# The start of a two-block transformer kernel: fewer idle products, row copies one pair ahead, and the first tile's products moved

## The chip, the cores and the metric

The kernel runs on one core of a Trainium2 chip. The metric is the device time of one execution in microseconds (us); smaller is better. Engines: TensorE (PE; its weight loads are listed apart as PEld), VectorE (DVE), ScalarE (ACT), GpSimd (POOL) and SyncE (SP), which issues nearly all DMA transfers.

## The reference, cut to what matters

Two blocks run one after the other on 256 tokens of width 1024. The first begins with an adaptive modulation, and only this beginning is touched:

```python
cs = jax.nn.silu(c)                        # c: (1, 1024)
for i in range(2):
    mod = cs @ ada_w[i] + ada_b[i]         # ada_w[i]: (1024, 3072)
    shift, scale, gate = jnp.split(mod, 3, axis=-1)
    h = x * (1.0 + scale[:, None, :]) + shift[:, None, :]
    y = moba_branch(h, ...) if i == 0 else gdn_branch(h, ...)
    x = layer_norm(alpha * x + gate[:, None, :] * y, ln_g[i], ln_b[i])
```

moba_branch starts with h @ w_in (1024 x 4096). Behind these two layers stands a second block with a linear-recurrence mixer, two kinds of attention and a gated feed-forward part; nothing of it changes.

## The kernel before, in words

Activations lie transposed, as eight channel tiles of 128 x 256 (channels by tokens). Every large product is computed with three products of reduced-precision float32: weights and inputs are each split into a high part (ScalarE, `w_hi`, `in_hi`) and the remainder (VectorE, `w_lo`, `in_lo`), and TensorE adds high by high, high by low and low by high. Weights come in pairs of units, 1 MB per transfer, into the four slots of `raw`; a unit is 128 outputs by 1024 inputs, and four units (0 to 3) are held split at a time.

The beginning works as follows. The shift and scale of layer 0 need 8 MB of modulation weights. They are loaded as eight pairs of 1 MB, pair p holding what channel tile p needs, into regions of SBUF that are still free (`load_ada`, L313). SyncE's order of issue is: parameters, pair 0, the first four projection units (two transfers), x, pair 1, then pairs 2 to 7, each behind a landing two places before it, then two transfers of `mixed` (projection units alternating with further modulation weights). Further `mixed` transfers (L297) wait for VectorE's count `lo_done`, which in this stage VectorE raises by two at the head of each round k of its loop (L1722).

For each pair p there is this chain:

1. `ada_products(p)` (L546, products at L554): TensorE multiplies cs by the pair's 256 columns, eight products in four column groups of the array.
2. `copy_rows(p)` (L1164, copy at L1169): ScalarE copies the rows from PSUM to SBUF.
3. `ada_columns(p)` (L558, L564): TensorE turns the rows to columns, two products.
4. VectorE adds the bias (L1724) and computes h of tile p (L1729).
5. ScalarE writes `in_hi` of tile p (L1178) and scales x_t (L1179); VectorE writes `in_lo` (L1732).
6. `start_tile(p)` (L568): TensorE adds tile p's part to units 0, 1 and 2, nine products (L573, L574, L577).

Each engine runs its instructions in the written order, with semaphores between engines. ScalarE's loop had, for each k: `copy_rows(k)`, wait for h of tile k, `in_hi`, scaling of x_t. TensorE's order was: pair 0's products and columns, 20 products whose result nobody reads (L585), pair 1's products, `start_tile(0)`, pair 1's columns, and then for p from 2: products, `start_tile(p - 2)` (from p = 3), columns. After the last two tiles come `unit(3)` and the projection loop (both through L387), in which VectorE also accumulates the rest of the modulation (L1743).

Of the kernel before, what the change touches and what calls it, by code (L numbers as in the profile page):

```python
# [38 lines left out]
KT = D // P  # L39
S = 256  # L40
# [6 lines left out]
FT = FF // P  # L47
UNIT = 8
FFN_IN = FT - KT
WARM = 20  # L50
MEM_IN = FT - KT
GROUP = 4
PAIR = 2
# [66 lines left out]
def _program(nc, io, ctx):  # L120
    def sb(name, shape, dt=F32):
        return ctx.enter_context(nc.sbuf_tensor(name, shape, dt))
# [16 lines left out]
    shared, start = {}, {}  # L139
# [9 lines left out]
    def sem(name):  # L149
        name = shared.get(name, name)  # L150
        if name not in sems:
            sems[name] = ctx.enter_context(nc.semaphore(name))
        return sems[name]

    def after(name, n):

        return sem(name), n + start.get(name, 0)
# [26 lines left out]
    cs_wide = sb("cs_wide", [P, KT, 32])[:]  # L184
# [7 lines left out]
    ps = ctx.enter_context(nc.psum_tensor("ps", [P, 8, 512], F32))  # L192
# [76 lines left out]
    def half(bank, k):  # L269
        return ps[:, bank, k * S:(k + 1) * S]  # L270

    def flat(t):
        return t.rearrange("p a b -> p (a b)")
# [105 lines left out]
    def _(pe):  # L379
# [166 lines left out]
        def ada_products(p):  # L546

            g = p + ADA_FIRST // PAIR
            pe.wait_ge(sem(f"slot_in{g % RAW}"), 16 * (g // RAW + 1))
            if p >= 2:  # L550
                pe.wait_ge(sem("ada_copied"), p - 1)
            for k in range(KT):
                q = 32 * (k % 4)
                mm = pe.matmul(ps[q:q + 32, 4 + p % 2, 0:S], cs_wide[:, k, :], ada_in[p][:, k * S:(k + 1) * S],  # L554
                               start=(k < 4), stop=(k >= 4))
            mm.then_inc(sem("ada_rows"), 1)

        def ada_columns(p):  # L558

            pe.wait_ge(sem("ada_copied"), p + 1)  # L560
            if p >= 2:
                pe.wait_ge(sem("mod_tile"), p - 1)
            for c in range(2):
                mm = pe.matmul(ps[:, 6 + p % 2, c:c + 1], ada_rows[p % 2][:, c * P:(c + 1) * P], one,  # L564
                               start=True, stop=True)
            mm.then_inc(sem("ada_columns"), 1)

        def start_tile(k):  # L568

            last = k == KT - 1  # L570
            pe.wait_ge(*after("in0_hi", k + 1))
            for u in range(3):
                pe.matmul(half(u, 0), w_hi[:, u, k * P:(k + 1) * P], in_hi[:, k, :], start=(k == 0), stop=False)  # L573
                pe.matmul(half(u, 0), w_lo[:, u, k * P:(k + 1) * P], in_hi[:, k, :], start=False, stop=False)  # L574
            pe.wait_ge(*after("in0_lo", k + 1))
            for u in range(3):
                mm = pe.matmul(half(u, 0), w_hi[:, u, k * P:(k + 1) * P], in_lo[:, k, :], start=False, stop=last)  # L577
                if last:
                    mm.then_inc(unit_done, 1)

        pe.wait_ge(sem("cs_wide"), 1)
        ada_products(0)
        ada_columns(0)
        for _ in range(WARM):
            pe.matmul(ps[0:32, 7, S:2 * S], cs_wide[:, 0, :], flat(cs_wide), start=True, stop=True)  # L585
        ada_products(1)
        pe.wait_ge(lo_done, 3)
        start_tile(0)
        ada_columns(1)
        for p in range(2, KT):  # L590
            ada_products(p)
            if p >= 3:
                start_tile(p - 2)
            ada_columns(p)
        start_tile(KT - 2)
        start_tile(KT - 1)
# [186 lines left out]
        for h in range(HEADS):  # L783
            if h % 4 == 0:
                pe.wait_ge(*after("gdn_qsq", h // 4 + 1))
            mm = pe.matmul(half(7, h // 4)[0:4, :], pick(h % 4, 4), qsq[h // 4][:, h % 4, :],
                           start=(h % 4 == 0), stop=(h % 4 == 3))
# [65 lines left out]
        for s in range(2):  # L853
            pe.wait_ge(*after("gdn_ps", 4 + s + 1))
            pe.wait_ge(*after("gdn_tt", 2 + s + 1))
            for m, n in mats(s):
                mm = pe.matmul(ps[0:C, 3 + 2 * s, n * C:(n + 1) * C], pm[C:P, m, :], tt_full[C:P, m, C:P],
                               start=True, stop=True)
# [44 lines left out]
        for s in range(2):  # L903
            pe.wait_ge(*after("gdn_rms", s + 1))
            for q in range(4):
                sel = ident[0:4, q:q + 1].to_broadcast([4, P])
                mm = pe.matmul(half((0, 1, 6, 7)[2 * s + q // 2], q % 2), sel, rows[0:4, (5, 3)[s], :],
                               start=True, stop=True)
# [67 lines left out]
        for h in range(4):  # L976
# [18 lines left out]
            for kt in range(2):  # L995
                mm = pe.matmul(half(7, 0), ml_vnat[:, kt, h * P:(h + 1) * P], pt["ml"][:, kt, :],
                               start=(kt == 0), stop=(kt == 1))
# [26 lines left out]
        for i in range(3):  # L1024
            for u in range(GROUP):
                n = first + GROUP * i + u
# [17 lines left out]
        for n in range(2):  # L1044
            for t in range(2):
                mm = pe.matmul(ps[:, 5, 2 * n + t:2 * n + t + 1], stat[:, n, t * P:(t + 1) * P], ident[:, 0:1],  # L1046
                               start=True, stop=True)
# [3 lines left out]
        for n in range(KT):  # L1051
            pe.wait_ge(*after("x_seed", n + 1))
            for t in range(2):
                pe.matmul(ps[:, 4 + 2 * t + n // 4, (n % 4) * P:(n % 4 + 1) * P], x_t[:, n, t * P:(t + 1) * P], ident,  # L1054
                          start=(n % 4 == 0), stop=False)
# [31 lines left out]
    def _(act):  # L1087
# [76 lines left out]
        def copy_rows(k):  # L1164

            act.wait_ge(sem("ada_rows"), k + 1)
            if k >= 2:
                act.wait_ge(sem("ada_columns"), k - 1)
            act.copy(ada_rows[k % 2], half(4 + k % 2, 0)).then_inc(sem("ada_copied"), 1)  # L1169
# [2 lines left out]
        for n in range(GROUP):  # L1172
            high("moba_in", n)
        for k in range(KT):
            if k:
                copy_rows(k)
            act.wait_ge(*after("h0", k + 1))
            act.copy(in_hi[:, k, :], first_h[:, k, :]).then_inc(sem("in0_hi"), 1)  # L1178
            act.activation(x_t[:, k, :], x_t[:, k, :], ACT.Copy, scale=ALPHA).then_inc(sem("x_alpha"), 1)  # L1179
# [188 lines left out]
        for g in range(4):  # L1368
# [4 lines left out]
            if g >= 2:  # L1373
                act.wait_ge(*after("gdn_gq", 4))
                act.wait_ge(*after("gdn_aqk", 2))
                n = g - 2
# [1158 lines left out]
```

## Time and profile before

| what | value |
|---|---|
| runs | 896.71, 898.83, 901.34 us, median 898.83 |
| the profiled execution | 899.2 us, of which 897.4 lie between its first and its last instruction (the span) |
| mean granted TensorE clock | 0.977 of full speed |
| busy share of the span | PE 96%, PEld 88%, DVE 68%, ACT 54%, POOL 6% |
| moved by DMA | 153.86 MB, mean 171 GB/s |

A busy share is an average over many stages. Matmuls are pipelined and their ends are modelled, so TensorE can show as busy while it does not run at its peak; the start of the next instruction is the better mark. Times inside the span are counted from its first instruction.

### The profile page before, as it was taken

The page shows a single profiled execution, that of the slowest core. Times are in us where ns is not written, and L with a number is a line of the kernel's source. Part 1 is how long each engine was busy: PE and PEld are TensorE (multiplying, and loading weights), DVE is VectorE, ACT ScalarE, POOL GpSimd, SP SyncE. Part 2 cuts the span into 40 slices and gives each one's busy share as a digit, 9 for nine tenths or more (in the row PEclk, how much of TensorE's full clock was granted, in tenths as well). Part 3 has the DMA queues.
Part 4 walks back from the last instruction along what each step waited for, and adds up shares of the span by engine and source line. Part 5 has one row for each costly group of instructions (what it writes and reads, how often), then busy time and mean ns, then how long its engine had stood idle before and what let it go on. Part 6 is the DMA issues. An engine that isn't in the chain of part 4 may idle for free. (4 is left out here: it accounts for less than half of the span.)

```text
span 897.4 us, 17672 instructions
## 1 busy us (share of the span) xinstructions
PE 860.0 (96%) x6592; PEld 789.9 (88%) x6592; DVE 614.1 (68%) x1071; ACT 480.7 (54%) x880; POOL 55.8 (6%) x55
## 2 busy tenths in 40 slices
PE   6999998989999999999999989999999999999997
PEld 3799977979998698998999778889999999999885
DVE  3397864778887854676786856646587788788643
ACT  3344564566684643567566435555745644455534
POOL 0000000300001100220000013200001021000000
PEclk9999999989998979999999999999999999999999
DMA  9889961504552421244454334343364455455531
GB/s 378 333 328 386 367 242 47 188 8 166 187 193 104 176 108 49 95 141 141 146 184 147 135 118 165 141 142 123 118 222 158 157 188 192 162 176 179 196 125 47
DMA packets 22013, 153.86 MB, mean 171 GB/s; under 512 B 2496, under 2 KB 2752, under 8 KB 3904
## 3 DMA queue, kind: packets, MB, share of 16 engines
q1 hardware_dynamic: 21168, 149.88, 46.1%
q0 software_dynamic: 784, 3.15, 1.0%
q8 instruction: 41, 0.67, 0.3%
q14 instruction: 20, 0.16, 0.1%
HBM read 151.97 MB, written 1.05 MB: 171 GB/s over the span
## 5 line engine op out<-in xcount | busy, mean ns | idle before, releaser
L1666 DVE TENSOR_TENSOR w_lo<-raw,w_hi 128x1024 fp32r<-128x1024 f32 x230 | 284.2, 1241 | 108.1 <-ACT w_hi L1106 107.3
L1106 ACT CAST w_hi<-raw 128x1024 fp32r<-128x1024 f32 (+1 forms) x230 | 239.8, 1050 | 174.7 <-PE ps L387 64.4
L387 PE MATMUL ps<-in_hi,w_hi 128*128 128x256 f32 x1192 | 172.9, 288 | 3.5 <-DVE w_lo L1666 2.2
L387 PE MATMUL ps<-in_lo,w_hi 128*128 128x256 f32 x1192 | 167.3, 283 | 0.0
L387 PE MATMUL ps<-in_hi,w_lo 128*128 128x256 f32 x1192 | 167.2, 283 | 0.0
L387 PEld LDWEIGHTS ps<-in_hi,w_hi 128*128 128x128 f32 x1192 | 154.5, 192 | 9.7 <-issue 4.7
L387 PEld LDWEIGHTS ps<-in_hi,w_lo 128*128 128x128 f32 x1192 | 153.8, 192 | 0.0
L387 PEld LDWEIGHTS ps<-in_lo,w_hi 128*128 128x128 f32 x1192 | 153.7, 192 | 0.0
L421 PE MATMUL ps<-in_hi,w_hi 128*128 128x256 f32 x140 | 38.4, 309 | 4.1 <-ACT in_hi L1260 3.1
L1888 DVE SCALAR_TENSOR_TENSOR proj<-work,params,proj 128x256 f32 (+1 forms) x72 | 34.7, 482 | 9.5 <-ACT proj L1267 3.3
L421 PE MATMUL ps<-in_hi,w_lo 128*128 128x256 f32 x140 | 36.9, 298 | 0.0
L1066 PE MATMUL ps<-w_hi,in_hi 128*128 128x512 f32 x88 | 34.2, 389 | 0.0
L1066 PE MATMUL ps<-w_hi,in_lo 128*128 128x512 f32 x88 | 34.2, 389 | 0.0
L1066 PE MATMUL ps<-w_lo,in_hi 128*128 128x512 f32 x88 | 34.2, 389 | 0.0
L1743 DVE SCALAR_TENSOR_TENSOR work<-raw,cs,work 128x1024 f32 x24 | 30.8, 1285 | 4.8 <-DVE w_lo L1666 2.0
L421 PEld LDWEIGHTS ps<-in_hi,w_hi 128*128 128x128 f32 x140 | 29.2, 209 | 4.8 <-issue 3.5
L481 PE MATMUL ps<-w_hi,in_hi 128*128 128x512 f32 x80 | 32.3, 403 | 0.0
L1562 ACT ACTIVATE proj<-ps,params 128x256 f32<-128x256 f32 x24 | 11.4, 473 | 38.8 <-PE ps L387 38.8
L481 PE MATMUL ps<-w_hi,in_lo 128*128 128x512 f32 x80 | 31.2, 390 | 0.0
L481 PE MATMUL ps<-w_lo,in_hi 128*128 128x512 f32 x80 | 31.2, 390 | 0.0
L421 PEld LDWEIGHTS ps<-in_hi,w_lo 128*128 128x128 f32 x140 | 29.2, 209 | 0.1
L2291 DVE SCALAR_TENSOR_TENSOR work<-work,params 128x256 f32<-128x256 f32 x44 | 21.3, 484 | 6.4 <-DVE work L2288 1.2
(399 smaller groups left out, 1283.4 us busy)
## 6 DMA issues: line engine op xcount, KB each, us to landing
raw<-in_mixed SPq DMA_DIRECT2D x24, 1024.0 KB, 7.1
raw<-in_ffn_up SPq DMA_DIRECT2D x22, 1024.0 KB, 4.8
raw<-in_gdn_in SPq DMA_DIRECT2D x16, 1024.0 KB, 4.8
raw<-in_w_in SPq DMA_DIRECT2D x16, 1024.0 KB, 4.8
raw<-in_merge SPq DMA_DIRECT2D x12, 1024.0 KB, 4.8
raw<-in_ffn_down SPq DMA_DIRECT2D x11, 1024.0 KB, 4.7
raw<-in_branch SPq DMA_DIRECT2D x6, 1024.0 KB, 4.9
raw<-in_moba_out SPq DMA_DIRECT2D x4, 1024.0 KB, 6.9
```

Source lines behind the costliest of these rows:

```text
L387: mm = pe.matmul(half(u, 0), w[:, u, k * P:(k + 1) * P], a[:, base + k, :], start=(n == 0 and k == 0), stop=(n == 2 and k == UNIT - 1))
L421: pe.matmul(half(u, 0), w[:, u, k * P:(k + 1) * P], in_hi[:, base + k, :], start=(k == 0 and n == 0), stop=False)
L481: mm = pe.matmul(ps[:, bank + t, :], a[:, base + k, t * P:(t + 1) * P], w[:, j, cols], start=(k == 0 and m == 0), stop=(k == KT - 1 and m ...
L1066: mm = pe.matmul(ps[:, 4 + 2 * t + c, :], a[:, k, t * P:(t + 1) * P], w[:, u, cols], start=False, stop=(k == FT - 1 and w is w_lo))
L1106: act.copy(w_hi[:, u, :], src).then_inc(hi_done, 1)
L1562: act.activation(proj[:, n, :], half(n % GROUP, 0), ACT.Identity, bias=param("merge_b", n)).then_inc(taken, 1)
L1666: dve.tensor_tensor(w_lo[:, u, :], src, w_hi[:, u, :].bitcast(F32), ALU.subtract).then_inc(lo_done, 1)
L1743: dve.scalar_tensor_tensor(a, unit_at(r, i, 8), cs[:, bass.ds((i % 2) * GROUP + u, 1)], a, ALU.mult, ALU.add).then_inc(lo_done, 1)
L1888: ins = dve.scalar_tensor_tensor(tile, cin[u][:, tap:tap + S].rearrange("p (a b) -> p a b", a=1), params[:, bass.ds(i * GROUP + (PCOL["gdn ...
L2291: dve.scalar_tensor_tensor(conved, cin[m][:, t:t + S], tap(t), conved, ALU.mult, ALU.add).then_inc(sem("ffn_conv"), 1)
```

## The change

Three edits. The idle products fall from 20 to 5 behind pair 0, and two more are put behind pair 1's products. On TensorE `ada_columns(1)` and `ada_products(2)` now come ahead of `start_tile(0)`. On ScalarE `copy_rows(k + 1)` stands ahead of the wait for h of tile k.

```diff
-WARM = 20
+WARM = 5
...
         pe.wait_ge(sem("cs_wide"), 1)
+        def warm(n):
+            for _ in range(n):
+                pe.matmul(ps[0:32, 7, S:2 * S], cs_wide[:, 0, :], flat(cs_wide), start=True, stop=True)
+
         ada_products(0)
         ada_columns(0)
-        for _ in range(WARM):
-            pe.matmul(ps[0:32, 7, S:2 * S], cs_wide[:, 0, :], flat(cs_wide), start=True, stop=True)
+        warm(WARM)
         ada_products(1)
+        warm(2)
+        ada_columns(1)
+        ada_products(2)
         pe.wait_ge(lo_done, 3)
         start_tile(0)
-        ada_columns(1)
-        for p in range(2, KT):
+        ada_columns(2)
+        for p in range(3, KT):
             ada_products(p)
-            if p >= 3:
-                start_tile(p - 2)
+            start_tile(p - 2)
             ada_columns(p)
...
         for k in range(KT):
-            if k:
-                copy_rows(k)
+            if k + 1 < KT:
+                copy_rows(k + 1)
             act.wait_ge(*after("h0", k + 1))
```

## Rows read from the trace of the kernel before

**Rows 1.** Stretches: us, PE, PEld, DVE, ACT, POOL busy, PEclk, DMA share, GB/s.

```profile
25.00:30.00 5.00, 4.80 (x41) 3.86 (x45) 1.60 (x6) 1.13 (x4) 0.00 (x0) 0.71 1.03 423
...
45.00:50.00 5.00, 5.00 (x44) 5.00 (x44) 4.46 (x5) 1.86 (x4) 0.00 (x0) 1.00 0.37 103
...
75.00:80.00 5.00, 5.00 (x44) 5.00 (x44) 4.50 (x5) 2.64 (x4) 0.00 (x0) 1.00 1.01 356
```

**Rows 2.** Order of time, SyncE's issues: start, us, queue, line, operation.

```profile
16.12 0.33 SPq L318 DMA_DIRECT2D core_b<-in_ada_first  x1
...
28.54 0.33 SPq L328 DMA_DIRECT2D raw<-in_mixed  x1
...
36.49 0.35 SPq L297 DMA_DIRECT2D raw<-in_mixed  x1
...
39.10 0.34 SPq L297 DMA_DIRECT2D raw<-in_mixed  x1
...
47.16 2.91 SPq L297 DMA_DIRECT2D raw<-in_mixed  x2
```

**Rows 3.** Waits of SyncE, 0 to 36 us: us in total, times, longest.

```profile
SPq L323 <- DMA work<-in_ada_first: 4.1, 1, 4.1
```

**Rows 4.** Order of time, TensorE, 5 to 27 us (idle before, in brackets).

```profile
6.23 1.93 PE L554 MATMUL ps<-work,cs_wide 128*32 128x256 f32 x16 [6.23 <-DMA work<-in_ada_first]
8.71 1.01 PE L564 MATMUL ps<-small,work 128*128 128x1 f32 x4 [0.54 <-ACT work L1169]
9.65 10.48 PE L585 MATMUL ps<-cs_wide 128*32 128x256 f32 x39
...
20.00 1.21 PE L554 MATMUL ps<-work,cs_wide 128*32 128x256 f32 x13
...
22.73 1.07 PE L554 MATMUL ps<-memkv,cs_wide 128*32 128x256 f32 x16
25.20 0.61 PE L564 MATMUL ps<-small,work 128*128 128x1 f32 x4 [1.39 <-ACT work L1169]
25.73 1.07 PE L554 MATMUL ps<-core_a,cs_wide 128*32 128x256 f32 x16
```

**Rows 5.** Order of time, TensorE, 32 to 43 us.

```profile
35.08 1.07 PE L554 MATMUL ps<-proj,cs_wide 128*32 128x256 f32 x16
36.08 0.38 PE L573 MATMUL ps<-in_hi,w_hi 128*128 128x256 f32 x1
...
37.26 0.50 PE L564 MATMUL ps<-small,work 128*128 128x1 f32 x4
37.69 1.07 PE L554 MATMUL ps<-proj,cs_wide 128*32 128x256 f32 x16
...
39.86 0.50 PE L564 MATMUL ps<-small,work 128*128 128x1 f32 x4
...
42.68 0.52 PE L387 MATMUL ps<-in_hi,w_hi 128*128 128x256 f32 x3
```

**Rows 6.** Stretches of half a microsecond, columns as in rows 1.

```profile
27.00:27.50 0.50, 0.50 (x5) 0.50 (x5) 0.35 (x1) 0.47 (x2) 0.00 (x0) 0.64 0.99 410
...
30.50:31.00 0.50, 0.50 (x9) 0.12 (x2) 0.39 (x1) 0.25 (x1) 0.00 (x0) 0.95 1.01 426
```

**Rows 7.** Order of time, TensorE, 60 to 130 us.

```profile
86.31 1.22 PE L387 MATMUL ps<-in_hi,w_hi 128*128 128x256 f32 x8 [0.29 <-DVE w_lo L1666]
```

**Rows 8.** Order of time, weight loads of the idle products, 9.5 to 20 us.

```profile
13.06 0.18 PEld L585 LDWEIGHTS ps<-cs_wide 128*32 128x32 f32 x1 [0.25 <-issue]
13.49 6.37 PEld L585 LDWEIGHTS ps<-cs_wide 128*32 128x32 f32 x30 [0.25 <-issue]
```

**Rows 9.** Order of time, ScalarE, around the rows of pair 2.

```profile
24.16 0.40 ACT L1178 CAST in_hi<-proj 128x256 fp32r<-128x256 f32 x1 [2.49 <-DVE proj L1729]
...
24.79 0.35 ACT L1169 COPY work<-ps 128x256 f32<-128x256 f32 x1
```

**Rows 10.** Stretch of the longest low clock, columns as in rows 1.

```profile
324.00:338.00 14.00, 13.34 (x136) 13.19 (x137) 7.12 (x11) 4.32 (x9) 0.70 (x1) 0.51 0.43 152
```

## The prediction

> **What bounds the kernel now.** I read the page first (TensorE busy 96% of the span, VectorE 68%, ScalarE 54%), then, because the diff touches only the beginning, the view by stretches, the order of time of each engine over the first 50 us, and SyncE's issues. In the stretches the reader is to see that there are two regimes. Until about 36 us the DMA engines are full: 1.03 of their share, 423 GB/s [rows 1]. What they bring is two pairs of projection weights, x and the eight modulation pairs, 1 MB each. After that they fall idle for a while (0.37 at 45 to 50 us) and are full again at 75 to 80 us [rows 1].
>
> SyncE's issues give the landings of the modulation pairs, because each issue there comes behind the landing two places before it. The issue at 16.12 had waited 4.1 us for pair 1 [rows 2, 3], so pair 1 is there at 16.1. The issue at 28.54 stands behind pair 6 [rows 2]; five pairs in 12.42 us are 2.48 us each, so pairs 2 to 7 land at 18.6, 21.1, 23.6, 26.0, 28.5 and 31.0.
>
> TensorE's order of time shows how late it is against that. Its products of pair 0 run at 6.23, as that pair lands. At 9.65 come the twenty idle products, 10.48 us of them, and the products of pair 1 start only as they end, at 19.97: 3.9 us after the pair landed [rows 4]. Pair 2 starts at 22.73 (4.1 late), pair 3 at 25.73 (4.6 late) [rows 4], pair 7 at 37.69 (6.7 late) [rows 5]. So in the second half of this stage TensorE, not DMA, sets the pace, and its lag is made of four pieces: the idle products; a gap of 1.39 us at 25.20, in which ada_columns(2) waits for ScalarE's copy [rows 4]; a stretch at half clock from 27.1 to 30.6 [rows 6]; and a period of 2.60 us (35.08 to 37.69 [rows 5]) against 2.48 for a landing. The stage ends at 42.68, where unit(3) starts [rows 5]. From there TensorE runs without a break to 86.31, where one wait of 0.29 us is seen [rows 7].
>
> **What each step costs at full clock.** From the products of pair 6 on [rows 5]: products 35.08 to 36.08, 1.00 us; one start_tile 36.08 to 37.26, 1.17; the two column products 37.26 to 37.69, 0.43; from ada_columns(7) to unit(3), with the last two tiles in it, 39.86 to 42.68, 2.82. At half clock the products take 1.93 and the columns 0.94 (8.71 to 9.65) [rows 4]. One idle product is two passes; a pass starts every 0.425 us until 13.49 and every 0.2125 us afterwards (thirty in 6.37 us) [rows 8].
>
> **Twenty idle products become five.** Ten passes from 9.65 take 4.25 us and end at 13.9. Pair 1 comes at 16.1, so TensorE is idle for 2.2 us and the products of pair 1 start at 16.15 in place of 19.97: 3.82 us earlier. The removed work costs nothing else, as nobody reads its result. What it did do is hold the clock, and that is the unknown of this change.
>
> **The clock.** Before, it rose at 13.49, with an unbroken run from 9.65 behind it [rows 4, 8]; it fell at 27.1, after the gap that ends at 25.20; it rose again at 30.6, with an unbroken run since 25.20 behind it [rows 4, 6]. In the new order the run that begins at 16.15 has the idle 2.2 us ahead of it, longer than the gap that came before the fall at 27.1. So I take TensorE to be at 1.2 GHz from 16.15 on, for as long as in these two cases: 3.84 or 5.4 us, until 20.0 or 21.6; I take 20.8. Half of that stretch is lost: 2.3 us (1.9 to 2.7). The bounds beyond that are no loss, if the clock of 13.49 outlives the gap, and a clock that stays down, both below as rivals.
>
> The Trainium skill (TensorE: Matmul & The Clock Gate, section HAM oscillation — how this bites in real kernels) tells of a loop whose bursts of matmuls are shorter than the DMA wait between them, so that each burst starts at the low clock. It speaks against this change, which opens such a wait ahead of pair 1; if it held for every pair the sum would be that of the third rival below. The fall at 27.1 behind a gap is the same behaviour [rows 4, 6].
>
> **The moves.** Two more idle products stand behind those of pair 1. They cover ScalarE's copy of pair 1 (0.35 us [rows 9] and some 0.2 of signals) with 0.85 us at full clock or 1.70 at half, so they cost up to 1.1 us over a bare wait; they are in the sum. start_tile(0) goes behind the products of pair 2; there it covers the copy of pair 2 with 1.17 us, and the wait of 1.39 (TensorE idle 23.7 to 25.2 [rows 4]) is gone.
>
> On ScalarE copy_rows(k+1) now stands ahead of in_hi(k). Before, the copy of pair 2 at 24.79 stood behind in_hi(1) at 24.16 and the scaling of x_t, and these behind VectorE [rows 9]. The new order makes in_hi(k) and, behind it, VectorE's in_lo(k) and all of VectorE's next round wait for the products of pair k+1: in_hi is done about 0.9 us and in_lo about 1.5 us after those products end (copy 0.35, cast 0.40 [rows 9], subtraction as long, signals). Their reader, start_tile(k), comes 2.60 us after that end, as the next start_tile, columns and products run first. So 1.1 us or more of cover is left; without it each tile would cost the missing part, up to eight times. No DMA is issued by any moved step. VectorE's count that frees SyncE's next loads (issued at 36.49 and 39.10 before [rows 2]) now also stands behind the copy: with the products of pairs 6 and 7 ending at about 32.1 and 34.7, it comes at 33.6 and 36.2, 2.9 us earlier than before though the end of the stage moves by 3.9. The missing 1 us has cover: the next issue is only at 47.16 [rows 2], and both transfers have long landed by then.
>
> **The sum.** From 16.15: products of seven pairs 7.00, six start_tile 7.02, six columns 2.58, two idle products 0.85, the end 2.82: 20.27 us at full clock, plus 2.3 for the low stretch: unit(3) starts at 38.7 in place of 42.68, a gain of 3.9 (3.5 to 4.4 by the bounds of the low stretch). By pieces it is 3.82 (start) + 1.5 (gap) + 1.55 (the low stretch at 27.1 gone: 25.73 to 42.68 is 16.95, and 15.4 by the durations above) + 0.2 (pair 1's products, partly before the clock had risen in full) − 0.85 − 2.3. No pair is waited for: products would start at 20.7, 23.3, 25.9, 28.5, 31.1 and 33.7, each 2.1 us or more behind its landing.
>
> Does the rest move along? From 42.68 on everything hangs on the end of the tiles: ScalarE's evacuation, its next casts, VectorE's parts, and through these SyncE's issue at 47.16. The DMA gap before 47.16 moves as a whole. So I let all of the 3.9 us through. The profiled execution took 899.2 us (span 897.4), 0.4 above the median of the runs shown; 899.2 − 3.9 is 895.3, and against the median 894.9 us. The low stretches further on (the longest at 324 to 338, clock 0.51 [rows 10]) can come or go when the work shifts; I give them 1.5 us both ways, no sum.
>
> **Rivals.** (1) The clock holds over the 2.2 us. For it: one fall behind one gap is all that these rows show, and the work around that gap was of other kinds. Against: that gap was the shorter of the two. Then unit(3) starts at 16.15 + 20.27 = 36.4, a gain of 6.3: 892.6 us; pairs 2 to 4 are then taken as they land.
>
> (2) The gain does not arrive. The stage behind, with DMA full and one wait at 86.31, is close to being fed too slowly [rows 1, 7]. If its transfers do not come earlier, that wait of 0.29 grows by the 3.9 and the time stays: 898.8; if they come earlier only as the two loads do (2.9), it is 895.9. Against it: DMA stands idle ahead of 47.16 and its restart hangs on TensorE.
>
> (3) Slower: the clock stays at 1.2 GHz through the stage. All 20.27 us double: unit(3) at 56.7, 14 us later, 912.8. It decides from the point at which the rise comes later than 28.7 (16.15 + 2 × 6.26); a stretch as long as the one at 324 to 338 [rows 10] would do it. Against it: at half clock a pair costs TensorE some 5.2 us and lands every 2.48, so there is no wait between the bursts, and the run that ended in the rise at 30.6 was of these same products, tiles and columns.
>
> **How the numbers follow.** Forecast 0.62: gain 2.7 to 5.0 with the later stretches, 893.8 to 896.1. Rival 1 0.13, rival 2 0.20 (894.9 to 899), rival 3 with any other loss 0.05. Range for 8 in 10: from rival 1 with some of the later stretches, 891.8, to most of rival 2, 898.2. Half a percent is 4.5 us, about what a measurement here can tell from no change (the three runs span 4.6). Above it lie rival 1 and a third of the forecast's cases: 0.34 faster; within it 0.61; slower 0.05.
>
> **What would show it.** Right: the products of pair 1 at about 16.2; ada_columns(2) without an idle time ahead of it; one low stretch that ends between 20 and 22 and no other before the stage ends; products in a period of 2.60; unit(3) near 38.7; the issue that was at 47.16 near 43.3. Wrong: TensorE waiting for in_hi or in_lo; the low clock beyond 23; or the gain at unit(3) lost by the wait that was at 86.31.

## The result and the profile after

The changed kernel takes 894.54 us in the median (893.28 to 899.82), the kernel before 897.71 (896.10 to 902.22), sixteen runs of each. The ratio is 0.9963, with a 95% interval from 0.9948 to 0.9978: 3.3 us faster (2.0 to 4.7). The forecast was 894.9 and a gain of 3.9.

The execution that was profiled happens to be the longest of the sixteen (899.82 us, span 898.0, mean clock 0.973), so its page must not be read as the typical case. The order of time of TensorE at the start of the changed kernel answers to [rows 4] and [rows 5]:

```profile
9.79 4.46 PE L584 MATMUL ps<-cs_wide 128*32 128x256 f32 x10
16.24 1.07 PE L554 MATMUL ps<-work,cs_wide 128*32 128x256 f32 x16 [1.98 <-DMA work<-in_ada_first]
17.13 1.51 PE L584 MATMUL ps<-cs_wide 128*32 128x256 f32 x4
18.57 1.02 PE L564 MATMUL ps<-small,work 128*128 128x1 f32 x4
19.51 1.93 PE L554 MATMUL ps<-memkv,cs_wide 128*32 128x256 f32 x16
...
23.46 0.85 PE L564 MATMUL ps<-small,work 128*128 128x1 f32 x4
24.24 1.93 PE L554 MATMUL ps<-core_a,cs_wide 128*32 128x256 f32 x16
...
28.44 1.07 PE L554 MATMUL ps<-core_b,cs_wide 128*32 128x256 f32 x16
...
31.04 1.07 PE L554 MATMUL ps<-proj,cs_wide 128*32 128x256 f32 x16
...
33.65 1.07 PE L554 MATMUL ps<-proj,cs_wide 128*32 128x256 f32 x16
...
41.23 1.12 PE L387 MATMUL ps<-in_hi,w_hi 128*128 128x256 f32 x8
```

The ten passes of the five idle products (9.79) are done at 14.26, the engine is idle for 1.98 us, and the products of pair 1 start as the pair lands, at 16.24; before, the first of them came at 19.76. They run at full clock, 1.07 us, although the ten passes ran at 1.2 GHz to their end (4.46 us for ten): the clock had risen only as they ended. The products of pairs 2 and 3 take 1.93: these are at 1.2 GHz again. No wait stands ahead of the columns of pair 2 (23.46). From 28.44 on the period is 2.60 as before, and unit(3) comes at 41.23 in place of 42.68 [rows 5]. The stretches show the clock (columns as in [rows 1]):

```profile
15.00:20.00 5.00, 3.76 (x32) 2.12 (x36) 1.01 (x4) 0.99 (x3) 2.60 (x1) 0.75 1.01 424
20.00:25.00 5.00, 5.00 (x37) 3.58 (x33) 1.23 (x4) 0.99 (x3) 0.06 (x1) 0.50 1.02 424
25.00:30.00 5.00, 5.00 (x45) 3.50 (x38) 1.00 (x3) 1.42 (x5) 0.00 (x0) 0.72 1.01 418
...
172.00:180.00 8.00, 7.78 (x41) 6.77 (x39) 3.83 (x9) 3.24 (x10) 0.37 (x1) 0.79 0.40 142
180.00:190.00 10.00, 6.89 (x46) 6.84 (x47) 7.14 (x21) 7.16 (x17) 0.00 (x0) 0.83 0.01 2
```

A mean of 0.75 in five microseconds means that half of them were at half clock: 2.5, 5.0 and 2.8 us, 10.3 us in all. A pair takes 4.73 us there (19.51 to 24.24) in place of 2.60, so 0.45 of the stretch was lost, 4.6 us. In this execution the stage therefore won only 1.45 us. The same reading of the stretch at 172 shows 3.4 us of low clock; the kernel before was at 1.00 there and low in the next one (0.66), where TensorE has nothing to do for 3 of the 10 us:

```profile
172.00:180.00 8.00, 7.63 (x51) 7.03 (x50) 4.01 (x10) 4.32 (x11) 0.95 (x1) 1.00 0.50 183
180.00:190.00 10.00, 6.89 (x42) 6.84 (x42) 8.05 (x24) 6.78 (x16) 0.00 (x0) 0.66 0.01 2
```

Matched instruction by instruction, the profile after is 0.78 us ahead of the one before up to 177 us, 0.91 behind it at 180 and 0.60 behind at the end. Before that, one step more was lost, at the single wait of the projection stage, which answers to [rows 7]:

```profile
85.53 1.21 PE L387 MATMUL ps<-in_hi,w_hi 128*128 128x256 f32 x8 [0.94 <-DVE w_lo L1671]
```

It is 0.94 in place of 0.29. So this execution is 0.6 us longer than the profiled one of before, while the median gains 3.3. What the change does must be told from the start of unit(3), called the stage end below, over several executions, and from the timed runs.

### The profile page after: what moved, and what is told of

It reads as the page before. It is cut to its first block and busy times, and to the rows that moved or that the text cites. A ratio compares the mean times of both kernels' runs of the same rounds, so it can differ in the third digit from the quotient of the medians.

```text
span 898.0 us, 17620 instructions
## 1 busy us (share of the span) xinstructions
PE 859.2 (96%) x6566; PEld 789.5 (88%) x6566; DVE 614.5 (68%) x1071; ACT 480.8 (54%) x880; POOL 56.8 (6%) x55
```

## The experiments

Twelve runs were made in three sets. Each was timed beside the kernel before on the same chip, and each has one profile. "The whole change" is the changed kernel. The first set holds the whole change again, the first count alone, the moves alone and ten idle products; the third holds the whole change for the third time, the kernel before again, and the second figures of count alone and of ten with the small loads early; the other four are the second. The column "low clock" is the time at 1.2 GHz from 16 us to the stage end, by the granted clock; where that reads 1.00 while the products take 1.94 us (count alone the first time, no idle product) it is read from their durations.

| kernel | stage end, us | idle ahead of pair 1, us | low clock, us | wait of the projection stage, us | ratio to before, 95% interval |
|---|---|---|---|---|---|
| before | 42.68; again 42.25 | 0; 0 | 3.4; 0 | 0.29; 1.10 | 1; again 1.0000 (0.9974 to 1.0026) |
| whole change | 41.23 | 1.98 | 10.3 | 0.94 | 0.9963 (0.9948 to 0.9978) |
| again | 37.48 | 1.95 | 0 | 0.52 | 0.9962 (0.9941 to 0.9983) |
| third | 39.65 | 2.20 | 6.8 | none | 0.9948 (0.9925 to 0.9970) |
| count alone | 39.00; again 38.02 | 1.96; 2.61 | 5.9; 3.4 | 0.21; none | 0.9987 (0.9966 to 1.0008); 0.9955 (0.9930 to 0.9980) |
| moves alone | 41.12 | 0 | 0 | none | 0.9999 (0.9978 to 1.0020) |
| ScalarE's order undone | 39.58 | 2.37 | 6.8 | 0.64 | 0.9972 (0.9946 to 0.9998) |
| second idle products left out | 39.28 | 2.54 | 6.8 | 0.21 | 0.9973 (0.9949 to 0.9997) |
| no idle product | 40.21 | 6.37 | 8.9 | 0.28 | 0.9983 (0.9960 to 1.0006) |
| ten idle products | 37.48 | 0.43 | 0 | none | 0.9945 (0.9924 to 0.9967) |
| ten, small loads early | 37.38; again 37.36 | 0.40; none | 0; 0 | none; none | 0.9932 (0.9908 to 0.9956); 0.9921 (0.9892 to 0.9950) |

**The whole change again, and a third time.** The edit is none.

> The changed kernel once more, for a second profile and more times. If the long low stretch of its first profile (17.5 to 27.8 us, unit(3) at 41.23) is one draw of many, as the clock theory has it, unit(3) comes at another place here, between 37 and 41.5, and the time lies some 3 us below before (894 to 895). If that stretch belongs to the new order, unit(3) is at 41 again, and the 3 us of the timed runs must come from later work.

> The changed kernel, third profile: unit(3) between 37.4 (clock kept) and 41.3 (low for 10 us), 39.3 if the low stretch is as long as in the runs without ScalarE's move or without the second idle products (6.8 us); time 3 to 3.5 us below before.

The order of time of TensorE in the second profile:

```profile
9.74 4.47 PE L584 MATMUL ps<-cs_wide 128*32 128x256 f32 x10
16.17 1.07 PE L554 MATMUL ps<-work,cs_wide 128*32 128x256 f32 x16 [1.95 <-DMA work<-in_ada_first]
17.06 1.03 PE L584 MATMUL ps<-cs_wide 128*32 128x256 f32 x4
18.01 0.61 PE L564 MATMUL ps<-small,work 128*128 128x1 f32 x4
18.66 1.07 PE L554 MATMUL ps<-memkv,cs_wide 128*32 128x256 f32 x16
...
23.86 1.07 PE L554 MATMUL ps<-core_b,cs_wide 128*32 128x256 f32 x16
...
27.28 1.07 PE L554 MATMUL ps<-proj,cs_wide 128*32 128x256 f32 x16 [0.75 <-DMA proj<-in_ada_first]
...
37.48 1.12 PE L387 MATMUL ps<-in_hi,w_hi 128*128 128x256 f32 x8
```

Same code, same idle time ahead of pair 1, and again ten idle passes at 1.2 GHz (4.47 us). But the clock that has risen by the time pair 1 lands does not fall: every products row from there on is 1.07 us long. Pairs 2 and 5 are now taken as they land, and the stage ends at 37.48. The third profile lies between, with a low stretch of 6.8 us by its rows:

```profile
15.00:20.00 5.00, 3.85 (x28) 2.11 (x32) 0.60 (x3) 0.99 (x3) 2.60 (x1) 0.70 1.00 421
20.00:25.00 5.00, 5.00 (x45) 3.37 (x43) 1.55 (x5) 0.99 (x3) 0.05 (x1) 0.62 1.01 421
25.00:30.00 5.00, 5.00 (x62) 3.97 (x58) 1.83 (x6) 1.99 (x6) 0.00 (x0) 1.00 1.01 418
```

Low for 10.3, 0 and 6.8 us, with stage ends of 41.23, 37.48 and 39.65: 3.75 us between the extremes. At 0.45 of the stretch 10.3 us cost 4.6, and the second profile gave back 0.75 of that, waiting for pair 5. The low stretch is a draw of the execution.

**The count alone**, twice.

```diff
-WARM = 20
+WARM = 5
```

> Only the count of idle products, twenty to five; both moves undone and the two idle products behind pair 1 left out. By the pieces of the sum: 3.8 us from the earlier start of pair 1, 1.5 from the low stretch at 27 us, 0.2, less 2.3 for a new low stretch from 16: 3.2 us faster, 894.5, with the gap ahead of ada_columns(2) still there (1.4 us). If the moves carry the gain instead, no more than 1 us faster.

> The count alone once more, as its first profile (unit(3) at 39.0, 3.7 us earlier) and its times (1.2 us faster) do not agree. If the profile was a lucky draw of the clock, unit(3) is at 40 to 42 here, in some cases with the gap ahead of ada_columns(2), and the time again 1 to 2 us below before. If the times were an unlucky draw of the later stretches, unit(3) is near 39 and the time 3 us below.

The stage ends are 39.00 and 38.02, as good as those of the whole change. The clock was drawn here too. In the first profile it had not risen when pair 1 landed (products of 1.94 us at 16.20 and still 1.62 at 20.93); in the second it had, and was low again from 16.2 to 19.6. The first set of times says 1.2 us faster, the second 4.0; the intervals meet between 0.9966 and 0.9980, and the second expectation's "unlucky draw" is the likelier reading, though it isn't shown. The gap ahead of the columns of pair 2 was expected at 1.4 us and is 0.50 and 0.72. The second profile shows why. First GpSimd and VectorE there, then the same two in the kernel before:

```profile
18.18 2.66 POOL L2344 MEMSET work<- 128x3072 f32 x1 [17.72 <-PE ps L554]
```

```profile
20.41 0.16 DVE L1724 TENSOR_TENSOR mod<-ps,params 128x2 f32<-128x2 f32 x1 [4.36 <-PE ps L564]
20.61 0.41 DVE L1729 TENSOR_SCALAR proj<-x_t,mod 128x256 f32<-128x256 f32 x1
```

```profile
21.32 2.66 POOL L2344 MEMSET work<- 128x3072 f32 x1 [20.87 <-PE ps L554]
```

```profile
22.84 0.16 DVE L1724 TENSOR_TENSOR mod<-ps,params 128x2 f32<-128x2 f32 x1 [6.87 <-PE ps L564]
23.04 1.09 DVE L1729 TENSOR_SCALAR proj<-x_t,mod 128x256 f32<-128x256 f32 x1
```

Before, h of tile 1 fell inside GpSimd's memset of 2.66 us and took 1.09 us; now the memset, which waits for the products of pair 1, is nearly over, and the same operation takes 0.41. That is 0.68 us of the gap of 1.39, and the count removes it there without any move. The operation is held more than slowed. In nine of the fourteen profiles it took 1.08 to 1.28 us, and in each of them it ended 0.13 to 0.15 us after the memset, wherever it had started. VectorE's subtraction for in_lo, inside the same memset, kept its 0.43. The second profile of the whole change shows all three, with nobody waiting:

```profile
17.33 2.66 POOL L2349 MEMSET work<- 128x3072 f32 x1 [16.87 <-PE ps L554]
```

```profile
18.02 0.43 DVE L1737 TENSOR_TENSOR in_lo<-proj,in_hi 128x256 fp32r<-128x256 f32 x1 [2.85 <-ACT in_hi L1183]
...
18.86 1.28 DVE L1734 TENSOR_SCALAR proj<-x_t,mod 128x256 f32<-128x256 f32 x1
```

**The moves alone.** The whole change, with twenty idle products.

```diff
-WARM = 5
+WARM = 20
```

> Only the moves (rows one pair ahead, first tile behind pair 2, two idle products behind pair 1), with twenty idle products kept. By the pieces: pair 1 still starts at 20, the gap of 1.4 us is gone, the two idle products cost 0.85, and the low stretch at 27 us goes with the gap (1.5): 2 us faster, 895.7. If the gap was hidden by the lag behind the landings anyway, no difference.

Pair 1's products start at 20.34 and the stage ends at 41.12, 1.6 us before the first profile of before and 1.1 before the second. The time is the same, 0.9999; an interval of ±2 us doesn't exclude 1.1. The 2 us of the expectation weren't there.

**ScalarE's order undone**, in the whole change.

```diff
-            if k + 1 < KT:
-                copy_rows(k + 1)
+            if k:
+                copy_rows(k)
```

> The changed kernel with ScalarE's order of before (the rows of pair k copied behind tile k-1's cast and scaling). By the cover worked out in the prediction: with the first tile's products behind pair 2's, the copy has 1.17 us of cover, so this order costs 0 to 0.3 us at one place, ada_columns(2); unit(3) and the time are the changed kernel's. If the copies' place is what carries the gain, a gap of 1.4 us stands ahead of ada_columns(2) again and the time is 1 to 2 us longer.

No wait stands ahead of the columns of pair 2 in its trace, and the stage ends at 39.58 with 6.8 us of low clock, beside 39.65 for the whole change with the same 6.8. By these two profiles the move on ScalarE is worth nothing in the stage where the first tile's products cover the copy; the timed runs (0.9972) can't tell.

**The second idle products left out**, in the whole change.

```diff
         ada_products(1)
-        warm(2)
         ada_columns(1)
```

> The changed kernel without the two idle products behind pair 1. If they are only cover, pair 1's columns come 0.3 us earlier at full clock (0.85 less the 0.55 of the copy) and 1.2 earlier at half clock, and where the clock is up pair 2's landing hides that: 0 to 1 us faster. If they carry the clock over the wait for the copy, the low stretch behind the landing of pair 1 is longer without them, and the time is that of the changed kernel or 1 us more.

The stage ends at 39.28, again with 6.8 us of low clock; the columns of pair 1 wait 0.47 us for the copy. It is 0.4 us earlier than the third profile of the whole change, inside the expected 0 to 1 us. They are cover and cost a little; no part of theirs in the clock is to be seen in this profile.

**No idle product at all.**

```diff
-WARM = 5
+WARM = 0
...
         ada_products(1)
-        warm(2)
         ada_columns(1)
```

> The changed kernel with no idle product at all (neither the five nor the two). Clock theory: TensorE is at 1.2 GHz when pair 1 lands and the rise comes 4 to 11 us later in every execution; unit(3) at 38.5 to 41.5, never at 37.5; about 1 us slower than the changed kernel and still some 2 us faster than before. If the idle products had no part in the clock, as fast as the changed kernel or 0.5 us faster.

```profile
16.33 1.94 PE L554 MATMUL ps<-work,cs_wide 128*32 128x256 f32 x16 [6.37 <-DMA work<-in_ada_first]
18.76 1.01 PE L564 MATMUL ps<-small,work 128*128 128x1 f32 x4 [0.49 <-ACT work L1173]
19.70 1.93 PE L554 MATMUL ps<-memkv,cs_wide 128*32 128x256 f32 x16
...
24.43 1.45 PE L554 MATMUL ps<-core_a,cs_wide 128*32 128x256 f32 x16
```

Products of 1.94 and 1.93 us up to pair 2, of 1.45 across the rise in pair 3: at 1.2 GHz until about 25, and the stage end is 40.21, as expected. The time is 0.9983, one of the two least gains among the kernels with an early pair 1 (the other is the first count alone, 0.9987), and its interval takes in no change.

**Ten idle products**, in the whole change.

```diff
-WARM = 5
+WARM = 10
```

> The changed kernel with ten idle products in place of five, so that the engine is busy until about pair 1's landing at 16.2 (15.8 if the clock rises at 13.5, 18.1 if it never does). Clock theory: what keeps the changed kernel from 36.4 at unit(3) is the low stretch behind the idle 2 us; here the clock stays up through the stage, unit(3) comes at 36.5 to 38 and the time is 1.5 to 2.5 us below the changed kernel's. Feed theory: an earlier end of the stage is given back at the one wait of the next stage (86.31 us before), which grows by as much, and the time is that of the changed kernel.

```profile
9.67 5.99 PE L584 MATMUL ps<-cs_wide 128*32 128x256 f32 x20
16.09 1.07 PE L554 MATMUL ps<-work,cs_wide 128*32 128x256 f32 x16 [0.43 <-DMA work<-in_ada_first]
...
18.58 1.07 PE L554 MATMUL ps<-memkv,cs_wide 128*32 128x256 f32 x16
...
27.28 1.07 PE L554 MATMUL ps<-proj,cs_wide 128*32 128x256 f32 x16 [0.82 <-DMA proj<-in_ada_first]
```

The engine is busy until 0.43 us before pair 1 lands, and the products run at 2.4 GHz from there to the end of the stage at 37.48. The whole change needed luck for that. The ratio is 0.9945, beside 0.9962 of the whole change on the same chip: 1.5 us, within the intervals of both.

**Ten idle products and the small loads early**, twice.

```diff
-WARM = 5
+WARM = 10
...
+        sp.dma_start(consts[:], io["consts"]).then_inc(sem("consts_in"), 16)
+        sp.dma_start(gdn_wg[:], io["gdn_wg"]).then_inc(sem("gate_w_in"), 16)
+        sp.dma_start(ml_wg[:], io["ml_wg"]).then_inc(sem("gate_w_in"), 16)
         for start, stop in ((0, 3), (3, 5)):
...
-            if start == 0:
-                sp.dma_start(consts[:], io["consts"]).then_inc(sem("consts_in"), 16)
-                sp.dma_start(gdn_wg[:], io["gdn_wg"]).then_inc(sem("gate_w_in"), 16)
-                sp.dma_start(ml_wg[:], io["ml_wg"]).then_inc(sem("gate_w_in"), 16)
```

> Ten idle products, and the three small loads (constants and two gate weights, 1.28 MB, issued at 72 to 74 us in the middle of the full DMA stretch) moved ahead of the projection loop's loads, where the DMA engines fall idle at 36 us. Feed theory: the wait near 82 to 86 us comes from these 3 us of transfers; it goes (0.3 to 0.9 us) and the time is 0.5 to 1 us below that with ten idle products alone. If the wait is not theirs, or the early loads hold up the next weights, no gain, or the wait turns up at 45 us.

> Ten idle products and the early small loads, beside the changed kernel on one chip: unit(3) at 37.4 again, since nothing is left to the draw ahead of pair 1, no wait before 115 us, and 2 us below the changed kernel. If the ten products only moved the draw, unit(3) at 39 or later.

Stage ends of 37.38 and 37.36, no low stretch, and no wait between the stage end and 115 us in either profile. The ratios, 0.9932 and 0.9921, are the best of the study; the second is 2.4 us below the whole change on the same chip (0.9948), again within the intervals. What the early loads add can't be told: ten idle products alone show no wait either.

**The kernel before again.**

> The kernel of before, for a second profile. The clock theory says that its stage too is a draw, but a narrower one, as the idle products run until the clock is up in any case: unit(3) between 41 and 43.5, products of pair 1 between 19.9 and 21.6; time ratio 1.

Stage end 42.25, the gap of 1.39 us ahead of pair 2's columns as before, pair 1's products at 20.89. Here the clock rose later (the idle products took 11.14 us) and didn't fall behind the gap. Its wait in the projection stage is 1.10 us. So even the kernel before has a wait there between 0.29 and 1.10: that wait isn't a price of the earlier stage end. With the stage end 5.2 us earlier it was 0.52 (again) and none (ten idle products).

## Why the prediction was right, and where it wasn't

**The bound and the start of pair 1: right.** TensorE was late against the landings, by its own idle products; with five of them pair 1's products start at 16.1 to 16.3 in every profile (forecast 16.15). The count alone ends the stage at 38.0 and 39.0; with twenty kept, the moves end it at 41.1. The size of the start is a little off: the rows put the first products of pair 1 at 19.76, under the last idle pass, and the 19.97 of the prediction is that pass.

```profile
19.76 0.42 PE L554 MATMUL ps<-work,cs_wide 128*32 128x256 f32 x3
19.97 0.38 PE L585 MATMUL ps<-cs_wide 128*32 128x256 f32 x1
```

So the start is worth 3.6 us and not 3.82, and the 0.2 that the sum put down to a clock not yet up belongs to this overlap: the clock was up from 13.49 [rows 8].

**The low stretch: right in kind, mis-sized and not drawn as told.** The prediction put one stretch of 3.84 to 5.4 us behind the idle 2 us, a loss of 2.3 us (1.9 to 2.7). The three profiles of the whole change have 10.3, 0 and 6.8 us. The failed step is "for as long as in these two cases": two rises of one execution were taken as the bounds of what another execution does. The engine ran without a gap from 16.2 in the first profile and still stayed at 1.2 GHz until 27.8. The low clock beyond 23 stands on the prediction's own list of signs of being wrong, and it came in the first profile and, by little, in the third (23.8). The start was not as told either: pair 1's products ran at full clock in the first profile, and the fall came at 17.5, with the engine at work. The first rival (the clock holds) had a chance of 0.13; its end of the stage came once in three, but there the clock rose behind the idle products and did not outlive the gap from before it. Why it fell in two of the three and not in the other stays open.

The Trainium skill (TensorE: Matmul & The Clock Gate, section What's actually happening) says that the transition varies from run to run, because the hardware's watch over the engine doesn't start with the kernel. The three profiles of one and the same kernel agree in that their changes come at different times: back at 2.4 GHz at 27.8, never low, and back at 23.8. Its section Why this matters for your kernels asks for no long idle gaps between bursts of matmuls. Here five idle products leave some 2 us. In five of the seven profiles with them, idle for 1.98 to 2.61 us, the clock was up and fell again at 16.2 to 17.5; in one it had not risen yet; in one it stayed. With ten, which leave 0.43 us or less, there was no low stretch in three profiles out of three.

**The gap: mis-sized.** The prediction gave the moves 1.5 us for the wait of pair 2's columns. Of that, 0.68 was the memset on GpSimd holding VectorE, which it didn't name, and the earlier pair 1 takes it away alone; 0.50 to 0.72 were left for the moves, against two idle products at 0.85 to 1.7. In the profiles the moves bring nothing to be seen on top of the count: 39.45 in the mean of three with them, 38.5 of two without, with 5.7 and 4.7 us of low clock in the mean. The difference in the clock is about half a microsecond of the one between the stage ends, so even at an equal clock no gain of the moves is left.

**The cover on ScalarE: right.** in_hi and in_lo, now behind the next pair's copy, hold up no tile in any profile; the period at full clock is 2.60.

**The rest moves along: right.** SyncE's issue that was at 47.16 [rows 2] came at 45.72 in the profile after, 1.44 earlier with a stage end 1.45 earlier, and at 41.96 in the second profile, 5.20 earlier with a stage end 5.20 earlier. The two loads ahead of it came 0.78 earlier (35.71 and 38.31) and had landed in time. The second rival, the gain eaten by the wait at 86, would have it grow with the gain: it is 0.94 at a gain of 1.45, 0.52 and none at 5.20, and 1.10 in the kernel before itself.

**The later stretches: too narrow for one execution.** I gave them 1.5 us both ways. From the stage end to the last instruction it is 854.7 us in the first profile of before and 856.8, 850.8 in the first two of the whole change: 6 us from the shortest to the longest. This is mostly the clock again. Against the first profile of before the second of the whole change is 5.2 us ahead at the stage end, 4.9 at 190 us, 8.0 at 300 and 9.1 at the end. From 270 to 290 us its granted clock is 1.00 against 0.83, and from 316 to 342 us 0.80 against 0.74. For the median of many runs 1.5 us is not refuted.

**The sum.** Stage ends gain 3.0 us on the means (42.47 of two, 39.45 of three), the timed runs 3.3 (2.0 to 4.7), against 3.9. The forecast time (894.9 against 894.54) is closer than the gain, as the kernel before came out 1.1 us below the 898.83 that it was taken from. The gain came out close because too small a loss on the clock stood beside too large a gain on the gap, with one execution in three in which there was no loss at all. Without any low stretch the sum said 36.4 and the profiles 37.4 to 37.5: pair 5 landed at 27.2 to 27.3 and not at 26.0, 3.2 to 3.7 us after pair 4, and TensorE waited 0.31 to 0.82 for it. So "no pair is waited for" holds in the new order only where a low clock or a late pair 1 delays TensorE. By SyncE's issues a late landing isn't peculiar to these four profiles: in eight others pair 5 is in time and pair 6 comes 3.4 to 3.8 us after it; the first profile of before, from which the prediction took an even 2.48, is one of only two in which both are in time. Why one landing is late, and why it is pair 5 with the clock up and pair 1 early, isn't settled.

## What to carry to other kernels

Idle products that keep TensorE's clock up should be as many as reach the next landing, neither twenty that run 4 us past it nor five that leave 2 us open. Ask of a stall what slows the operation it waits for: here half of it was another engine's memset, and it left by itself when the count moved the timing. Where the clock decides a stage, one profile is one draw; compare the stage over several profiles before a term of the sum is trusted to a microsecond.

## What the runs showed of the hardware that was not expected

TensorE can stay at 1.2 GHz for 10 us while it runs without a gap (17.5 to 27.8 in the first profile after). And the clock can rise in an idle time: in the second profile of the whole change the ten idle passes come 0.43 us apart to the last, as at 1.2 GHz, the engine then does nothing for 1.95 us, and the next products run at 2.4 GHz (1.07 us).

The granted clock's column says 1.00 before the first change of the clock on record. With no idle product it does so at 15 to 20 us, where the products take 1.94 us, the duration at 1.2 GHz:

```profile
15.00:20.00 5.00, 3.18 (x24) 1.72 (x28) 0.91 (x3) 0.99 (x3) 1.65 (x1) 1.00 1.01 423
```

At the start of a program the duration of a known instruction is the better sign.

A memset of 2.66 us on GpSimd held a VectorE operation with one tensor input (tensor_scalar, 1.08 to 1.28 us in place of 0.41) until 0.13 to 0.15 us after its own end, in nine profiles. It did not hold one with two (tensor_tensor, 0.42 to 0.43 us inside it).
